# Stick-breaking heads: each pair's mixing divided over two steps, three weight buffers, one softplus buffer, one signal per bank of scores

**Trace summary.** The page is one execution under the profiler, slowest core; times in us unless marked ns, Lnnn a source line. Parts: engine busy times, 40 slices in busy tenths (PEclk is TensorE's granted clock), DMA queues, the critical chain, the costliest instruction groups (busy, mean ns, idle before and its releaser), DMA issues. The chain is left out here.

```text
span 2694.5 us, 29422 instructions
## 1 busy us (share of the span) xinstructions
PE 2540.2 (94%) x12385; PEld 1919.2 (71%) x12385; DVE 1234.4 (46%) x1665; ACT 858.1 (32%) x1197; POOL 480.1 (18%) x370
## 2 busy tenths in 40 slices
PE   8999999999999999999999989999998999979873
PEld 6888887756888888888888756888886657744321
DVE  4333346544553434544446554553434576442213
ACT  4322242265322324322233255322223443231002
POOL 3201230002220223211230002320123113021111
PEclk9999999979999999999999988999999999989997
DMA  4222232201333323333232200233323210349995
GB/s 164 87 94 102 86 133 92 78 1 47 125 133 127 131 75 126 144 123 112 98 106 94 78 17 32 94 148 134 116 95 102 76 63 2 127 168 403 420 420 239
DMA packets 54954, 337.45 MB, mean 125 GB/s; under 512 B 8234, under 2 KB 8370, under 8 KB 17698
## 3 DMA queue, kind: packets, MB, share of 16 engines
q1 hardware_dynamic: 49634, 323.36, 31.9%
q0 software_dynamic: 5040, 12.15, 1.3%
q10 hardware_dynamic: 144, 0.00, 0.0%
HBM read 331.29 MB, written 12.59 MB: 128 GB/s over the span
## 5 line engine op out<-in xcount | busy, mean ns | idle before, releaser
L227 DVE TENSOR_TENSOR w_lo<-ring,w_hi 128x1024 fp32r<-128x1024 f32 x358 | 461.5, 1298 | 649.2 <-ACT w_hi L224 648.7
L205 PE MATMUL psum<-h_hi,w_hi 128*128 128x512 f32 x1904 | 753.2, 396 | 5.0 <-ACT h_hi L224 4.2
L205 PE MATMUL psum<-h_lo,w_hi 128*128 128x512 f32 x1904 | 744.2, 391 | 3.5 <-POOL h_lo L227 2.5
L205 PE MATMUL psum<-h_hi,w_lo 128*128 128x512 f32 x1904 | 743.5, 391 | 0.0
L224 ACT ACTIVATE w_hi<-ring 128x1024 fp32r<-128x1024 f32 x358 | 370.9, 1040 | 772.5 <-PE psum L205 710.3
L205 PEld LDWEIGHTS psum<-h_hi,w_hi 128*128 128x128 f32 x1904 | 359.0, 189 | 87.7 <-issue 12.0
L205 PEld LDWEIGHTS psum<-h_lo,w_hi 128*128 128x128 f32 x1904 | 359.0, 189 | 84.0 <-issue 6.5
L205 PEld LDWEIGHTS psum<-h_hi,w_lo 128*128 128x128 f32 x1904 | 358.8, 188 | 75.3
L205 PE MATMUL psum<-hidden_hi,w_hi 128*128 128x512 f32 x704 | 273.9, 389 | 0.0
L205 PE MATMUL psum<-hidden_lo,w_hi 128*128 128x512 f32 x704 | 273.9, 389 | 0.0
L205 PE MATMUL psum<-hidden_hi,w_lo 128*128 128x512 f32 x704 | 273.9, 389 | 0.0
(11 more groups left out here) (217 smaller groups left out, 2153.4 us busy)
## 6 DMA issues: line engine op xcount, KB each, us to landing
ring<-ffn_in SPq DMA_DIRECT2D x88, 1024.0 KB, 5.0
expert_ring<-moe_in SPq DMA_DIRECT2D x52, 1024.0 KB, 26.9
ring<-ffn_out SPq DMA_DIRECT2D x32, 1024.0 KB, 5.0
expert_ring<-moe_down SPq DMA_DIRECT2D x26, 1024.0 KB, 28.1
ring<-w_mod SPq DMA_DIRECT2D x24, 1024.0 KB, 4.8
ring<-mix_w_in SPq DMA_DIRECT2D x20, 1024.0 KB, 4.8
ring<-moe_in SPq DMA_DIRECT2D x12, 1024.0 KB, 27.6
ring<-ffn_out SPq DMA_DIRECT2D x16, 512.0 KB, 4.0
```

The lines of the kernel that those rows point to most:

```text
L205: return self.e.matmul(out, lhsT, rhs, start=start, stop=stop, skip_group_check=loose) if self.e else UNBUILT
L227: return self.e.tensor_tensor(out, a, b, op) if self.e else UNBUILT
```

**Old kernel.**

- median of three runs: 2704.56 us (2702.34 to 2705.92)
- profiled execution, its own time: 2696.31 us
- its span in the trace: 2694.5 us
- mean granted TensorE clock: 0.969
- TensorE (PE) busy: 2540.2 us (94%)
- VectorE (DVE) busy: 1234.4 us (46%)
- ScalarE (ACT) busy: 858.1 us (32%)
- GpSimd (POOL) busy: 480.1 us (18%)

**Computes.**

```python
z = jnp.einsum("bqhd,bkhd->bhqk", qi, k) * scale
mask = kpos[None, :] < qpos[:, None]
log_beta = jax.nn.log_sigmoid(z)
log_not = jnp.where(mask, jax.nn.log_sigmoid(-z), 0.0)
remain = lax.cumsum(log_not, axis=3, reverse=True) - log_not
w = jnp.where(mask, jnp.exp(log_beta + remain), 0.0)
return jnp.einsum("bhqk,bkhd->bqhd", w.astype(v.dtype), v)
```

**Modification.** The mixing of a pair of heads is no longer done whole in the even step. Its first key tile (512 columns of each head) stays there, the other three (768 columns of each head) go to the odd step after it. The result is copied out in that odd step, not in the even one. The weights lie in three buffers in turn, the third of which was the second softplus buffer; softplus has one buffer. The scores send one signal for each bank, and each of the three pieces of Abs waits for its own bank. The mixing of the last pair stays whole. Number and shapes of the instructions stay as they are.

```diff
--- before.py
+++ after.py
@@ -847,6 +847,9 @@
 
         at = SOFT * T + 1280 * i if i < 4 else (TEMP + 2) * T
         return mix_mem[layer][0][:, at:at + 1280]
+
+    def weights_of(layer, head):
+        return soft(layer, (3, 4, 2)[head % 3])
 
     def vpad_of(layer):
         return mix_mem[layer][0][:, VPAD * T:VPAD * T + 2 * (PAD + T)].rearrange("p (t n) -> p t n", t=2)
@@ -922,8 +925,8 @@
         for i in range(SB_HEADS):
             if i + 1 < SB_HEADS:
                 sb_scores_tensor(e, L, i + 1)
-            if i and i % 2 == 0:
-                sb_out_tensor(e, L, i - 2)
+            if i >= 2:
+                sb_out_tensor(e, L, i // 2 * 2 - 2, (1, 2, 3) if i % 2 else (0,))
             if i:
                 sb_mix_tensor(e, L, i)
             if i in (0, 3):
@@ -971,7 +974,7 @@
             for k in range(4, KD - 1):
                 part(n, k)
             if n == 0:
-                sb_out_tensor(e, L, SB_HEADS - 2)
+                sb_out_tensor(e, L, SB_HEADS - 2, range(NT))
         for n in range(2):
             part(n, KD - 1).then_inc(*products.inc((("mix_out", L, 0), n), *[("sub", subs[1])] * n))
 
@@ -996,7 +999,8 @@
             n = T - kt * P
             e.matmul(psum[:, banks[bi], c:c + n], k[rows, kt * P:(kt + 1) * P], q[rows, kt * P:T], c == 0, False, loose=True)
             m = e.matmul(psum[:, banks[bi], c:c + P], exact("ident"), exact("not_before"), False, True, loose=True)
-        m.then_inc(*sb_scored.inc((L, i)))
+            if kt != 1:
+                m.then_inc(*sb_scored.inc((L, i, bi)))
 
     def sb_mix_tensor(e, L, i):
         banks = SB_BANKS[i % 2]
@@ -1013,18 +1017,20 @@
                 if part is h_lo and kt in (0, SB_ORDER[-1]):
                     m.then_inc(*suffixed.inc((L, i, kt)))
 
-    def sb_out_tensor(e, L, i):
-
-        claim(e, SB_OUT, *(y_lo_v.at((L, Y_SB + i // 2, p)) for p in range(2)))
+    def sb_out_tensor(e, L, i, tiles):
+
+        if tiles[0] == 0:
+            claim(e, SB_OUT, *(y_lo_v.at((L, Y_SB + i // 2, p)) for p in range(2)))
         for h in (i, i + 1):
             e.wait_ge(*sb_weight.at((L, h, 2)))
-        for kt in range(NT):
+        for kt in tiles:
             off, n = SB_PART[kt][0], T - kt * P
             e.wait_ge(*v_scaled(L, kt))
             for h in (i, i + 1):
                 m = e.matmul(psum[rows_of(h), SB_OUT, kt * P:T], mix_tile(L, V_SB + kt)[:, h * HEAD:(h + 1) * HEAD],
-                             soft(L, 3 + h % 2)[:, off:off + n], kt == 0, kt == NT - 1)
-        m.then_inc(*sb_mixed.inc((L, i), (L, i + 1)))
+                             weights_of(L, h)[:, off:off + n], kt == 0, kt == NT - 1)
+        if tiles[-1] == NT - 1:
+            m.then_inc(*sb_mixed.inc((L, i), (L, i + 1)))
 
     def ret_scores_tensor(e, L, i):
         rows = rows_of(i)
@@ -1130,9 +1136,9 @@
             conv(2)
             if i + 1 < SB_HEADS:
                 sp_low_vector(e, L, i + 1)
-            if i and i % 2 == 0:
+            if i >= 3 and i % 2:
+                sb_out_vector(e, L, i - 3)
                 sb_out_vector(e, L, i - 2)
-                sb_out_vector(e, L, i - 1)
             conv(3)
             if i in (0, 3):
                 n = i // 3
@@ -1188,12 +1194,9 @@
             e.tensor_tensor(out, out, turn, ALU.add).then_inc(*rotated.inc((L, i, n)))
 
     def sb_scores_vector(e, L, i):
-        sp, ex = soft(L, 1 + i % 2), soft(L, 0)
+        sp, ex = soft(L, 1), soft(L, 0)
         e.wait_ge(*sb_log.at((L, i)))
-        if i >= 2:
-            e.wait_ge(*sp_low.at((L, i - 2)))
-        else:
-            e.wait_ge(*ret_mixed.at((L, 2 + i)))
+        e.wait_ge(*(sp_low.at((L, i - 1)) if i else ret_mixed.at((L, 2))))
         for bi, (a, b) in enumerate(SB_SPANS):
             e.scalar_tensor_tensor(sp[:, a:b], psum[:, SB_BANKS[i % 2][bi], 0:b - a], 0.0, ex[:, a:b], ALU.max,
                                    ALU.add).then_inc(*softplus.inc(*[(L, i)] * (bi == 2)))
@@ -1201,7 +1204,7 @@
     def sp_low_vector(e, L, i):
         e.wait_ge(*sp_high.at((L, i)))
         e.wait_ge(*softplus.at((L, i)))
-        e.tensor_tensor(sp_part(h_lo, i), soft(L, 1 + i % 2), sp_part(h_hi, i).bitcast(F32), ALU.subtract).then_inc(
+        e.tensor_tensor(sp_part(h_lo, i), soft(L, 1), sp_part(h_hi, i).bitcast(F32), ALU.subtract).then_inc(
             *sp_low.inc((L, i)))
 
     def conv_taps_vector(e, L, a, b):
@@ -1295,9 +1298,9 @@
                 sb_weights_scalar(e, L, i)
             if i + 1 < SB_HEADS:
                 sp_high_scalar(e, L, i + 1)
-            if i and i % 2 == 0:
+            if i >= 3 and i % 2:
+                sb_out_scalar(e, L, i - 3)
                 sb_out_scalar(e, L, i - 2)
-                sb_out_scalar(e, L, i - 1)
             if i in (0, 3):
                 n = i // 3
                 if n:
@@ -1348,10 +1351,10 @@
 
     def sb_scores_scalar(e, L, i):
         ex = soft(L, 0)
-        e.wait_ge(*sb_scored.at((L, i)))
         if i:
             e.wait_ge(*softplus.at((L, i - 1)))
         for bi, (a, b) in enumerate(SB_SPANS):
+            e.wait_ge(*sb_scored.at((L, i, bi)))
             e.activation(ex[:, a:b], psum[:, SB_BANKS[i % 2][bi], 0:b - a], ACT.Abs).then_inc(*sb_abs.inc())
         e.wait_ge(*sb_abs.now())
         e.activation(ex, ex, ACT.Exp, scale=-1.0).then_inc(*sb_log.inc())
@@ -1359,9 +1362,9 @@
         e.activation(ex, ex, ACT.Ln, bias=K("one")).then_inc(*sb_log.inc((L, i)))
 
     def sb_weights_scalar(e, L, i):
-        w = soft(L, 3 + i % 2)
-        if i >= 2:
-            e.wait_ge(*sb_mixed.at((L, i - 2)))
+        w = weights_of(L, i)
+        if i >= 3:
+            e.wait_ge(*sb_mixed.at((L, i - 3)))
         for bi, (a, b) in enumerate(SB_SPANS):
             e.wait_ge(*suffixed.at((L, i, 0 if bi == 0 else SB_ORDER[-1])))
             e.activation(w[:, a:b], psum[:, SB_BANKS[i % 2][bi], 0:b - a], ACT.Exp).then_inc(*sb_weight.inc((L, i, bi)))
@@ -1372,7 +1375,7 @@
         else:
             e.wait_ge(*products.at(("v" if i else "v_first", L)))
         e.wait_ge(*softplus.at((L, i)))
-        e.activation(sp_part(h_hi, i), soft(L, 1 + i % 2), ACT.Copy).then_inc(*sp_high.inc((L, i)))
+        e.activation(sp_part(h_hi, i), soft(L, 1), ACT.Copy).then_inc(*sp_high.inc((L, i)))
 
     def sb_out_scalar(e, L, i):
         rows, k = rows_of(i), Y_SB + i // 2
```

**Forecast.** A loop of scores, mixing, suffix sums and ScalarE's weights was taken to bind the heads, with neither TensorE nor ScalarE full. Divided mixing 9 us plus bank signals 7 us gave 16 us: 2704.6 to about 2689 us, range 2677 to 2700.

**Outcome.** The kernel needs nearly the same time, 0.31% less.

| | before | after |
|---|---|---|
| median | 2702.34 us (9 runs) | 2694.12 us (9 runs, 2690.13 to 2695.48) |
| ratio of the times | | 0.9969, 95% interval 0.9961 to 0.9978 |
| span of the profiled execution | 2694.5 us | 2692.4 us |
| the two stretches of the heads, together | 204.45 us | 197.84 us |

The account below looks back on a forecast made before the run.

Parts of the forecast that it names:

- Abs runs under the scores, 7 us: In the heads, two of Abs's three pieces, about 1.0 of 1.36 us, run under the scores; half of 14 steps count: 7 us.
- Out of each even step 2.0 us, into each odd one 0.5 us, 9 us in all: Dividing the heads' mixing takes 2.0 us from six even steps and adds 0.5 us to six odd ones: 9 us gained.
- the odd term: In each odd step about 1.8 us of idle TensorE takes most of the moved mixing; 0.5 us lost.
- its way to a slower kernel: Odd steps at low clock, copies delaying Abs: 1.4 us more in each of six, even steps giving nothing; 2713 us; slower 0.04.
- The copies: In the odd step ScalarE, now with both output copies, delays Abs; part of the 2713 us case, no size of its own.
- One softplus buffer and three weight buffers cost nothing: In the heads one softplus buffer costs nothing: VectorE already runs head i's low part ahead of head i+1's softplus.
- The gain reaches the end: Behind the heads TensorE is bound by its own work, so the whole 16 us reaches the kernel's end.

**Why the prediction was right or wrong.**

The forecast was 2689 us, 16 us faster than its 2704.6 us of before: 7 us by a signal for each bank of scores and 9 us by the divided mixing. Measured were 2694.12 us against 2702.34, 8.2 us faster. The main cause is the signals, and beside them the copies of the heads' output, which the change moved on its way; the division itself bought nothing that can be measured. With the signals alone the kernel was 7.3 us faster (4.1 to 10.3), with signals and moved copies but the mixing whole, as before, 9.5 us faster (5.9 to 13.2), and with all of it 8.4 us (5.9 to 10.5). The moved copies alone gave 7.3 us too (4.6 to 10.0), so the times don't say which of the two parts is larger. The traces do, with one execution each: counted from the retention heads' mixing ahead of a block's heads to their last mixing, both blocks together got 5.0 us shorter by the signals alone, 3.3 us by the copies alone, 6.0 us by both, and 4.9 us by the full change.

The time lies within the forecast's 2677 to 2700 us, and part of that is luck: the larger of its two terms came to nothing, and a gain that it had not counted, the copies', stood in for some of it.

Below, a step runs from the start of one head's scores to the start of the next head's; steps 2 and 4 are the even ones and 3 and 5 the odd ones that are compared, in each of the two blocks.

- **Abs runs under the scores, 7 us: right within the noise.** With this part alone an odd step fell from 9.52 to 8.54 us, just the 1.0 us of two of the three pieces, another from 9.49 to 8.80, and the kernel by 7.3 us (4.1 to 10.3), of which its trace shows 5.0 us in the two blocks.
- **Out of each even step 2.0 us, into each odd one 0.5 us, 9 us in all: this is the step that failed, and in it the 0.5 us.** With the division but one signal for all scores, as before, the four even steps took 48.9 us instead of 56.5, 1.9 us less each, and the four odd steps took 46.9 us instead of 39.3, 1.9 us more each. That kernel was 3.5 us faster (0.5 to 6.2), and part of that is the copies'. In the full change the even steps took 52.8 us, 0.9 us less each than before, and the odd steps 44.0 us, 1.2 us more each.
- **Why the odd term was mis-sized.** One cause is the clock: the forecast set about 2.0 us of mixing against 1.8 us in which TensorE idled, and had read that idle time in a step at full clock. In the four odd steps without the signals the granted clock was 0.85, 0.72, 0.85 and 0.73. In the first of them the rest of the mixing took 2.63 us instead of 1.52, and in all four TensorE was busy but for some 0.14 us, so it bound them. The other cause is that the forecast spent one idle time twice. The signals shorten ScalarE's chain in an odd step and leave 0.83 to 1.11 us of the 1.81 us. With the rest of the mixing in it TensorE binds the step even at full clock: 9.42 us, where the same step took 8.80 us with the signals alone. Signals with the mixing whole and the copies moved took 91.9 us for steps 2 to 5 of both blocks, the full change 96.8 us. It got 4.5 us back from step 6 to the last head's suffix sums: there the rest of the mixing runs while TensorE would else wait 2.12 us for the last head's high part (0.98 and 0.67 us are left), and the clock was 1.00 and 0.74 instead of 0.87 and 0.77. In the end the full change's two blocks took 247.9 us and the other kernel's 246.9. So the division comes to nothing.
- **The clock.** The forecast had the low clock as its way to a slower kernel, and some of it came: it named 1.4 us more in each odd step, and 1.2 us came. The granted clock in the odd steps 3 and 5 was 1.00, 1.00, 1.00 and 0.68 before and 0.85, 1.00, 0.84 and 0.73 after; the odd step took 9.42 us at 1.00 and 12.48 us at 0.73. The low clock lies in the heads' part of either kernel (mean 0.82 and 0.80 in the two blocks before, 0.82 and 0.81 after), and falls on other work when the order changes; in the full change it also lies on the retention heads' mixing ahead of the first block, which took 4.03 us instead of 2.38. The Trainium skill ("TensorE: Matmul & The Clock Gate", Part 1: The HAM clock gate) says that the low level is the default and that activity releases it. The trace agrees in part: in the full change a step of 15.24 us at a mean clock of 0.59 came behind 3.64 us of idle TensorE, but TensorE was busy for all of its 15.24 us, and steps with idle time in them ran at 1.00.
- **The copies were priced with the wrong sign.** The forecast named them only as a delay of Abs in the odd steps; with signals and copies moved an odd step took 8.55 us, with the signals alone 8.54. Once moved, VectorE's two copies (1.40 us) no longer stand ahead of the last retention norm, on which ScalarE's chain to the output product waits: 5.65 us became 4.22 us, and from the last head's sums to the last mixing both blocks together took 31.5 us instead of 35.9. Twice 1.43 us of these 4.4 us are the chain; in the rest the clock has a part, which was 0.81 and 0.72 there before and 0.89 in both blocks after. Moved alone, they made the kernel 7.3 us faster (4.6 to 10.0), of which the trace shows 3.3 us in the blocks. The Trainium skill ("DVE: scalar operands, raw-bit mode, write accounting and state across instructions", section 5) says that VectorE's queue is one in-order queue. The traces agree: the norm's first instruction started 2.84 us after the start of the last low part (1.49 us long) with the copies ahead of it, and 1.40 us after it without them.
- **One softplus buffer and three weight buffers cost nothing.** Not tried by themselves. In the trace of the full change the softplus of heads 1 to 7 waits last for ScalarE in both blocks, and not for the low part that frees its buffer. The kernel with signals and moved copies has the old buffers and its interval covers the full change's ratio.
- **The gain reaches the end.** Right between the blocks: from the last mixing of the first block to the first suffix sum of the second there are 920.80 us before and 920.81 us after. Behind the second block single executions differ too much to show it.

**What to carry to other kernels.**

Idle time of an engine can be sold once: where two parts of a change both count on the same gap, take the second one's gain from the gap that the first leaves. A copy or norm that stands in an in-order engine's program at the end of a loop belongs to the chain that follows the loop; look there for whoever waits for the next instruction. And where the clock moves between two levels inside a loop, compare sums over many steps, cut well ahead of the changed code, and by medians of many runs, not one step.

**What the runs showed of the hardware.**

Taking TensorE work out of a step can leave it as long as it was, by the clock: with the twelve mixing matmuls left out a step took 12.39 us at clock 0.59, with them 12.48 us at 0.73. And the clock can be low in a step that TensorE fills wholly: 16.40 of 16.40 us busy at 0.63 with the signals alone, right ahead of a step with 0.83 us idle at 1.00. What sets the moments of its fall and rise here was not tried.
